# Mixer router products: turned rows stationary and 16 weight columns moving, in place of column-grouped partial sums

**Profiler page.** How to read it: one execution, slowest core, us unless ns; L and a number is a source line. 1 busy time by engine, 2 the same in 40 slices (tenths; PEclk the granted TensorE clock), 3 DMA queues, 4 the chain that set the end, 5 groups by cost and what they waited for, 6 DMA issues and landing times. The chain is left out here.

```text
span 3506.9 us, 58258 instructions
## 1 busy us (share of the span) xinstructions
PE 3326.3 (95%) x21917; PEld 2831.3 (81%) x21917; DVE 2149.8 (61%) x4025; ACT 1614.4 (46%) x2481; POOL 622.3 (18%) x801
## 2 busy tenths in 40 slices
PE   7999999999999999999999499999999999999992
PEld 5777777677788778787777399999999999999991
DVE  3655555454698888655555766655555555655556
ACT  3656666453444444445444244444444444444443
POOL 1111101341122222043333101011111101111102
PEclk9999999999999999999999599999999999999996
DMA  7444444456655555666665555555555555555577
GB/s 237 167 135 152 150 146 154 160 192 192 187 168 167 152 171 153 189 224 201 207 209 191 207 180 167 173 173 171 166 171 173 173 173 167 168 173 173 170 253 283
DMA packets 540756, 633.07 MB, mean 181 GB/s; under 512 B 82433, under 2 KB 421985, under 8 KB 540577
## 3 DMA queue, kind: packets, MB, share of 16 engines
q1 hardware_dynamic: 492768, 484.99, 42.9%
q0 software_dynamic: 40944, 135.07, 12.2%
q10 hardware_dynamic: 6864, 10.60, 0.8%
HBM read 504.72 MB, written 125.86 MB: 180 GB/s over the span
## 5 line engine op out<-in xcount | busy, mean ns | idle before, releaser
L2994 DVE TENSOR_TENSOR moe_w_lo<-c_w_raw,moe_w_hi 128x2048 fp32r<-128x2048 f32 x192 | 439.9, 2291 | 346.7 <-ACT moe_w_hi L2905 346.6
L111 PE MATMUL moe_pg<-c_parts,moe_w_hi 128*128 128x320 f32 x2048 | 635.3, 310 | 0.5 <-DVE c_parts L3033 0.4
L113 PE MATMUL moe_pg<-c_parts,moe_w_lo 128*128 128x320 f32 x2048 | 633.5, 309 | 0.0
L112 PE MATMUL moe_pg<-c_parts,moe_w_hi 128*128 128x320 f32 x2048 | 633.5, 309 | 0.0
L2905 ACT CAST moe_w_hi<-c_w_raw 128x2048 fp32r<-128x2048 f32 x192 | 364.8, 1900 | 104.2 <-PE moe_pd L3172 90.2
L111 PEld LDWEIGHTS moe_pg<-c_parts,moe_w_hi 128*128 128x128 f32 x2048 | 384.6, 188 | 2.0 <-DVE c_parts L3033 0.9
L112 PEld LDWEIGHTS moe_pg<-c_parts,moe_w_hi 128*128 128x128 f32 x2048 | 384.6, 188 | 0.6
L113 PEld LDWEIGHTS moe_pg<-c_parts,moe_w_lo 128*128 128x128 f32 x2048 | 384.6, 188 | 0.0
L111 PE MATMUL gla_pd<-c_parts,gla_w_hi 128*128 128x512 f32 x640 | 260.8, 407 | 11.4 <-DVE c_parts L1265 6.5
L113 PE MATMUL gla_pd<-c_parts,gla_w_lo 128*128 128x512 f32 x640 | 253.0, 395 | 0.0
L112 PE MATMUL gla_pd<-c_parts,gla_w_hi 128*128 128x512 f32 x640 | 252.3, 394 | 0.0
(11 more groups left out here) (420 smaller groups left out, 7352.3 us busy)
## 6 DMA issues: line engine op xcount, KB each, us to landing
c_w_raw<-in_w_gate_e_dram SPq DMA_DIRECT2D x64, 1024.0 KB, 4.7
c_w_raw<-in_w_up_e_dram SPq DMA_DIRECT2D x64, 1024.0 KB, 4.7
c_w_raw<-in_w_down_e_dram SPq DMA_DIRECT2D x64, 1024.0 KB, 4.8
c_w_raw<-in_w_in_dram SPq DMA_DIRECT2D x80, 512.0 KB, 3.8
c_w_raw<-in_w_in_dram SPq DMA_DIRECT2D x35, 1024.0 KB
mix_sg<-scratch_gate SPq DMA_DIRECT2D x40, 512.0 KB, 5.9
scratch_gate<-gla_sg POOLq DMA_DIRECT2D x79, 256.0 KB, 2.8
c_h_raw<-scratch_hT SPq DMA_DIRECT2D x33, 512.0 KB, 6.9
```

The costliest lines, as they stand in the source:

```text
L111: pe.matmul(out, w_hi, x_hi, start=start, stop=False)
L112: pe.matmul(out, w_hi, x_lo, start=False, stop=False)
L113: return pe.matmul(out, w_lo, x_hi, start=False, stop=stop)
L2994: dve.tensor_tensor(w_lo[:, m % 2], w_raw[:, m % 2], w_hi[:, m % 2].bitcast(F32), ALU.subtract).then_inc(s_wlo, 1)
```

**Starting point.**

| what | number |
|---|---|
| time, median of 3 runs | 3501.66 us (3501.57 to 3505.04) |
| profiled execution: time, span | 3508.62 us, 3506.9 us |
| TensorE (PE) busy over the span | 3326.3 us, 95% |
| PE busy in 1740 to 1830 us (mixer loop), granted clock | 88.46 of 90 us, 1.00 |
| VectorE busy in the same window | 52.81 us |
| PE busy in 1915 to 1945 us (last block's tail), granted clock | 23.70 of 30 us, 0.88 |
| column-grouped product L2378, records, median | 320, 273 ns |
| second product L2384, records, median | 40, 263 ns |
| router-bias product L2389, records, median | 32, 263 ns |
| ordinary matmuls around one second product: start of the last before, of the second after | 1906.84 and 1907.53 us |

**Task.**

```python
x = x + gt1 * rms_norm(token_mixer(h, p, l), p['norm_post_mix'][l])
h = rms_norm(x, p['norm_pre_ffn'][l]) * (1 + sc2) + sh2
...
aff = jax.nn.softmax((xf @ w_router).astype(jnp.float32), axis=-1)   # (T, 1024) @ (1024, 16)
g, idx = lax.top_k(aff.T, cap)
```

**Modification.** The turned rows xT become the stationary operand and the unpadded router weights (128 x 16 for each k) the moving one; all eight products add up in one PSUM region of 128 x 16. The second product, the VectorE copy of the partial sums, the 0/1 matrix and the zero padding go; the copy of the logits follows the first product.

```diff
-        wr, wra = K.pos[:, 9:17], M.sb("wra", [P, 2, KD, 32])
-        l4, pick = K.pos[:, 0:8].rearrange("p t e -> p (t e)"), K.pos[:, 8]
+        wr, wra = K.pos[:, 9:17], M.sb("wra", [P, 2, KD, N_EXP])
...
-        p_r = M.ps("p_r", [P, P + N_EXP])
-        p_4, p_l = p_r[:, 0:P], p_r[:, P:P + N_EXP]
+        p_l = M.ps("p_l", [P, N_EXP])[:]
...
-                def keep_parts(b, t):
+                def keep_sums(b, t):
                     n = b * TPB + t
                     dve.wait_ge(s_l, n + 1)
-                    wait(dve, s_lb, n)
-                    dve.tensor_copy(l4, p_4).then_inc(s_l4, 1)
-
-                def keep_sums(b, t):
-                    n = b * TPB + t
-                    dve.wait_ge(s_lb, n + 1)
                     dve.tensor_copy(K.logit[:, n], p_l).then_inc(s_lr, 1)
...
                         if b and m in (3, 5, 7, 9):
-                            keep_parts(b - 1, (m - 3) // 2)
-                        if b and m in (4, 6, 8, 10):
-                            keep_sums(b - 1, m // 2 - 2)
+                            keep_sums(b - 1, (m - 3) // 2)
...
                     for k in range(KD):
-                        ins = pe.matmul(p_4[k % 4 * 32:k % 4 * 32 + 32], wra[:, group(b), k], xT[:, k], start=k < 4, stop=k >= 4)
+                        ins = pe.matmul(p_l, xT[:, k], wra[:, group(b), k], start=k == 0, stop=k == KD - 1)
                     ins.then_inc(s_l, 1)
-
-                def logit_sum(b, t):
-                    n = b * TPB + t
-                    pe.wait_ge(s_l4, n + 1)
-                    pe.matmul(p_l, l4, pick, start=True, stop=True).then_inc(s_lb, 1)
...
                         if b and m in (3, 5, 7, 9):
                             logits(b - 1, (m - 3) // 2)
-                        if b and m in (4, 6, 8, 10):
-                            logit_sum(b - 1, m // 2 - 2)
```

More of the change, by code:

```diff
@@ L1914, in phase_mix @@
         p_x = [M.ps(f"p_x{i}", [P, 4, P]) for i in range(2)]
-        p_r = M.ps("p_r", [P, P + N_EXP])
-        p_4, p_l = p_r[:, 0:P], p_r[:, P:P + N_EXP]
+        p_l = M.ps("p_l", [P, N_EXP])[:]
         s_c, s_r = M.sem("router_loaded"), M.sem("router_step")
-        s_l4, s_lb, s_lr, s_pick = M.sem("parts_kept"), M.sem("parts_summed"), M.sem("sums_kept"), M.sem("router_padded")
+        s_lr = M.sem("sums_kept")
         s_a, s_ahi, s_alo = K.mix_a, M.sem("a_hi"), M.sem("a_lo")
@@ L2257, in _ @@
                         if b == 0 and m == 1:
-                            dve.tensor_reduce(pick, K.ident[:].rearrange("p (j i) -> p i j", j=4)[:, 0:N_EXP], AX, ALU.add)
-                            dve.memset(wra[:], 0.0).then_inc(s_pick, 1)
-                            dve.wait_ge(s_pick, 1)
                             dve.wait_ge(s_c, 16)
                             for g in range(2):
-                                dve.tensor_tensor(wra[:, g, :, 0:N_EXP], wr, K.a2[:, g].unsqueeze(2).broadcast_to([P, KD, N_EXP]),
+                                dve.tensor_tensor(wra[:, g], wr, K.a2[:, g].unsqueeze(2).broadcast_to([P, KD, N_EXP]),
                                                   ALU.mult)
@@ L2287, in _ @@
                         norm_x(dve, LAST, t - 1)
[L2288 to L2291, removed]
+                        keep_sums(LAST, t - 1)
                 scale_mix(LAST, 3)
-                keep_parts(LAST, 2)
                 add_x(dve, LAST, 3)
@@ L2302, in _ @@
                     keep_logits(LAST, t)
-                keep_parts(LAST, 3)
                 keep_sums(LAST, 3)
@@ L2442, in _ @@
                         logits(LAST, t - 2)
-                    if t == 3:
-                        logit_sum(LAST, 1)
                     if t:
                         turn_x1(LAST, t - 1)
-                    if t == 2:
-                        logit_sum(LAST, 0)
                 logits(LAST, 2)
-                logit_sum(LAST, 2)
                 turn_x1(LAST, 3)
                 logits(LAST, 3)
-                logit_sum(LAST, 3)
         done(K, M)
```

**Predicted.** The prediction took TensorE to bound the mixer's main loop. Main loop +12.5 us less 6.1 us of waits gives +6.4, plus 1.5 for the tail: +8 us, 3509.5 us, range 3506 to 3512.5.

**After the run.** Run time stayed within half a per cent, up by 0.21%.

The changed kernel takes 3510.85 us (median of 11 runs), the kernel before 3502.47 us (11 runs): ratio 1.0021, 95% interval 1.0014 to 1.0029, that is 5 to 10 us slower. The forecast was 3509.5 us.

The account below looks back on a forecast made before the run.

Parts of the forecast that it names:

- The price of the new product: Router products of each token tile: sixteen passes reloading a full stationary operand cost 1.01 us more per tile (2.25 against 1.24).
- The second product: Each token tile on TensorE: removing this product saves 0.23 us, leaving net +0.78 us per tile, +12.5 us over 16 tiles.
- The two removed waits: TensorE's waits per block for the previous tile's sums and the kept parts: main loop gets back 3.9 + 2.2 = 6.1 us.
- 6.4: Main loop's net loss in us: +12.5 us for 16 tiles, less the 6.1 us of removed waits.
- The tail: Last block's tail: longer product at an average clock of 0.88, less a saved copy and hand-over; +1.5 us, between 0.5 and 3.5.
- The 0.78 us: Last block's tail: the product ahead of the last output tile delays that tile by 0.78 us.
- The way to the other side: VectorE and ScalarE gain extra slack, tail's chain shortens: about +4 us, 3505.5 us, no measurable slowdown; within 0.2% given 0.31.

**Why the prediction was nearly right in its sum, and where it missed.**

The main cause of the slowdown is the operand swap on an engine that bounds the blocks: it costs TensorE 1.01 us per tile. With VectorE's copies moved ahead, so that TensorE no longer waits for them in the blocks, a block of the kernel before took 95.81 us; with the turned rows stationary and nothing else different in the blocks it took 99.85 us, 4.04 us more for four tiles. The changed kernel keeps 1.23 us of that per block, since the second product (0.235 us a tile) and two waits (1.87 us a block) leave with it. The loss inside the mixer is 6.7 us (393.1 to 399.8 us), within the interval of 5 to 10 us around the measured 8.4 (3502.47 to 3510.85).

- **The price of the new product, +1.01 us a tile, read from the bias product that already had the form.** Right: 2.25 us around it, as read. The reason given, that each pass reloads a full stationary operand, fits what the runs show. With 128 columns moving in place of 16 the stretch stayed at 2.25 us, so the moving side is not what fills the 0.106 us of a pass. Adding up in one place is not it either: the turning of rows, with 128x128 loads too but a place of its own for each pass, takes 0.099 us a pass. At half the clock a pass takes 0.22 us (3.60 us for sixteen). No run changed the size of the load alone. The Trainium skill, "TensorE: Matmul & The Clock Gate", section "LDWEIGHTS (loading the stationary operand)", has a load take its columns over 1.2 in nanoseconds; worked out for 128 columns, an estimate of 107 ns. The pace of the trace agrees at the full clock with 0.106 us a pass, and at half the clock is about double; the records of single loads overlap and last 0.19 us. The Trainium skill, "TensorEngine Tiling (Array Packing)", section "Performance Considerations", advises for a right-hand side of 32 columns to swap the operands and use four column groups. That is the form of the kernel before, with its 16 columns padded to 32, and the trace agrees that it is the faster one: its sixteen passes took 0.57 us (1556.10 to 1556.67), the new ones 1.70 us.
- **The second product, 0.23 us a tile.** Right: with the waits out of the way, blocks with the new product took 99.85 us with the second product and its copy and 98.91 us without, 0.235 us a tile.
- **The two removed waits, 6.1 us in four blocks by the rows of waits.** Too small. This is the step that missed most. The kernel before with VectorE's copies moved ahead, and nothing else, runs its blocks in 95.81 us in place of 97.68: the waits were worth 1.87 us a block, 7.5 us in all. The row of a wait counts the idle time alone, 1.54 us a block; the starts of the matmuls around the two waits show 1.88 us. What fills the difference is not shown. So the blocks cost 4.9 us (4 x 1.23), not 6.4.
- **The tail, +1.5 us.** Slightly too small. The last block with its tail grew by 3.1 us (100.0 to 103.1 us from its first turning to the last logits), of which 1.2 us are what each block pays, leaving 1.8. The low clock was named only as an average of 0.88; the last product ran at 0.50, and that is the tail's main cost: from its start to the copy of its logits it is 2.14 us before (1940.29 to 1942.43) and 3.64 us after (1938.54 to 1942.18). With seven ordinary matmuls put into the waits ahead, the clock stayed at 1.00 and the last block with its tail was 1.9 us shorter. So with the clock held nothing of the 1.8 us is left. The 0.78 us that the prediction put down for the product ahead of the last output tile does not show beside what each block pays; the tail, too, lost waits for VectorE (four before, of 0.41 to 0.74 us, none of them after).
- **The way to the other side, that slack beyond the two waits would leave only +4 us.** It went part of the way: the waits gave back 1.4 us more than their rows (7.5 against 6.1), but no other wait was there to be won; PE is busy for all 98.9 us of a block now.

The two misses, 1.5 us less in the blocks and 0.3 us more in the tail, make 6.7 us in the traces. That the times show 8.4 and the forecast said 8 is partly luck: it lies within the interval and proves none of the terms. The traces don't place the remaining 1.7 us. Behind the last logits the changed kernel is 0.85 us shorter (1563.41 against 1564.26), and ahead of the first turning the traces differ by up to 7.9 us, whatever the kernel. So whether they are more than spread stays open.

**What to carry to other kernels.**

For an f32 product with few columns on one side, try the small side stationary, in column groups if it fits: here, with the large side stationary, sixteen passes cost 1.70 us in place of 0.57, and sparing a second product of 0.235 us didn't pay for that. What a wait costs is better read from the starts of the instructions around it than from its row. And where an engine waits once a block for a small copy, first look where that copy stands in the other engine's order: moving it gained 1.87 us a block here, with no other change, and 5.4 us of the kernel's time (1.8 to 8.1).

**What the runs showed of the hardware.**

- TensorE's clock fell in the middle of a loop in which it was nearly always busy. In the run with the new product, but with the second product and VectorE's order of the kernel before, a wait of 0.99 us stood ahead of a block's third product. There the granted clock was 0.50 from 1689 to 1692 us, though PE counted as busy for 1.89 of the 2.00 us before; two blocks took 102.62 and 104.21 us where the first, at 1.00, took 101.05. In that trace the fall came at or shortly behind the third product in three of four blocks. With the wait gone and the same products, all four ran at 1.00, the three measured ones in 99.85 us. With the wait of 0.98 us but the grouped product of 0.64 us, as in the kernel before, the blocks ran at 1.00 too.
- Moving 128 columns in place of 16 under the same stationary operand was free (2.25 us both times), and in the tail the granted clock was then 1.00, not 0.76, with a last product of 2.05 us, not 3.60.
- Two waits with 1.53 us of idle time cost 1.88 us by the starts of the matmuls around them, and taking them away gained 1.87 us.
